# Split products of the dense stages issued one half of the tokens after the other

## The chip, the core and the metric

One core of a Trainium2 chip runs the whole kernel in one launch. The metric is device time in microseconds, the median over runs. TensorE multiplies and writes PSUM, which has 8 banks of 512 float32 per partition; ScalarE, VectorE and the DMA queues (issued by SyncE and ScalarE) work beside it.

## The reference, cut to what matters

One step of a network with two layers over 640 tokens (512 latent, 128 context) and a model width of 1024. All weights are float32. The dense products are these:

```python
def swiglu(h, w_in, w_out):
    gate, up = jnp.split(h @ w_in, 2, axis=-1)
    return (jax.nn.silu(gate) * up) @ w_out
...
    proj = h @ w_in                                   # even_mixer, layer 0
...
    out = jnp.concatenate([ya, yb], axis=-1) @ w_out  # even_mixer
...
    z, xbc, dt_raw = split_last(h @ w_in, ODD_COLS)   # odd_mixer, layer 1
...
    return y @ w_out, jnp.stack(st, 1)                # odd_mixer
...
def block(x, mods, nw, fw_in, fw_out, mixer, params, init_state):
    sh1, sc1, g1, sh2, sc2, g2 = mods
    h = rms_norm(x, nw[0]) * (1 + sc1) + sh1
    out, state = mixer(h, init_state, *params)
    x = x + g1 * out
    h = rms_norm(x, nw[1]) * (1 + sc2) + sh2
    x = x + g2 * swiglu(h, fw_in, fw_out)
    return x, state
```

Between them stand the recurrent mixers (mLSTM, RWKV-7, SSD), which the change doesn't touch.

## The kernel before

Features lie on the 128 partitions and tokens in the free dimension, so an activation is 8, 16 or 22 tiles of 128 x 640. Stages follow one another with a fence between them. A dense stage goes over output tiles of 128 features. For each, SyncE fetches a block of weights into one of four slots of `ring`; ScalarE rounds it to a high part and VectorE makes the low part (`high_of`, L286, and `low_of`, L289, both into `w_split`); TensorE does the *unit*, `unit_split`; then ScalarE or VectorE reads the result out of PSUM.

A unit works on an output tile (or, for long sums, on a part of one: 8 + 8 + 6 tiles of k in the ffn output, 8 + 8 in the output of layer 1). Float32 accuracy comes from three products for each tile k of the sum: high weights with high activations, high with low, low with high. Each is done for the 320 tokens of the left half and the 320 of the right half, and the two halves of the result lie in two neighbouring banks (`bank[:, 2 * pr + b, ...]`). So a unit has 8 x 3 x 2 = 48 products, all on L280. In the order before, `for b in range(2)` is innermost: left, right, left, right. In the ffn input, the right half has two more columns, 322, that carry the shift of the norm (`more=2`).

What orders the work around a unit:

- `low_done`: the low part of its weights (VectorE). The ffn input has four places in `w_split`, the other stages two, so that their weights are split while the unit before runs.
- `psum_free`: its pair of banks has been read. There are two or three pairs in turn.
- `rhs_done`: in the first unit of a stage (in each part of the first output tile, where an output tile has several) the activations themselves are still being split. TensorE then waits before each k until VectorE has made the low part of tile k (L301, in the ffn input L1957, in the output of layer 1 L1803).
- `at_k={4: summed}`: in unit 1 of the ffn input, the row sums of the norm (L1894) are issued ahead of k = 4. They wait for `ad_s`, VectorE's additions of the squares (L1965). Behind unit 1 stands L1903, which spreads the factors over the partitions. In the output of layer 1 the same two steps are L1775, behind unit 3, and L1780, behind unit 4.
- The last product of a unit increments `unit_done`, for which the reader of its result, the next splitting of weights and the next fetch wait.

The stages that use `unit_split` are the input of layer 0 (32 units, `stage_even_in`), the output of layer 0 (8, `stage_out`), in each layer the ffn input (44, `stage_ffn_in`) and the ffn output (24, `stage_out`), and the output of layer 1 (16, `stage_od_out`). Layer 1's input projection has its own code, at L2336, between the steps of the SSD.

Of the kernel before, what the change touches and what calls it, by code (L numbers as in the profile page):

```python
# [113 lines left out]
def _build(ctx, nc, a, outs):  # L114
# [150 lines left out]
    def unit_split(ws, pr, kt, high, low, v, low_done, first=True, last=True, rhs_done=None, more=0, at_k={}):  # L265


        pe = eng_of["pe"]
        pe.wait_ge(*low_done)
        if first:  # L270
            pe.wait_ge(psum_free[pr], v + 1)
        for k in range(kt):
            st, en = first and k == 0, last and k == kt - 1
            if k in at_k:
                at_k[k]()
            if rhs_done is not None:
                pe.wait_ge(rhs_done[0], rhs_done[1] + k + 1)
            for n, (w, r) in enumerate(((0, high), (0, low), (1, high))):
                for b in range(2):
                    mm = E.matmul(bank[:, 2 * pr + b, 0:HT + more * b], w_split[:, ws, w, k, :],  # L280
                                  r(k)[:, b * HT:(b + 1) * HT + more * b],
                                  start=st and n == 0, stop=en and n == 2)
        mm.then_inc(unit_done, 1)
# [270 lines left out]
    def stage_even_in(h, qk, vo, pb, gates):  # L554
# [31 lines left out]
        def pe(pe):  # L586
            v = v0 // 2
            for s in range(4):
                unit_split(2 + s % 2, s % 2, KD, narrow_high, narrow_low, v + s // 2, (wl_s, s + 1),
                           rhs_done=(hl_s, 0) if s == 0 else None)  # L590
            with pe.Fori(0, NU // 4 - 1) as i:
                for s in range(4):
                    unit_split(2 + s % 2, s % 2, KD, narrow_high, narrow_low, i * 2 + (v + 2 + s // 2),
                               (wl_s, i * 4 + (s + 5)))
# [1061 lines left out]
    def stage_out(rhs, w, split, gate_at, high=wide_high, low=wide_low):  # L1656
# [23 lines left out]
        def pe(pe):  # L1680
            for n in range(nu):
                o, m = n // len(split), n % len(split)
                unit_split(2 + n % 2, o % 2, split[m], lambda k, k1=k0[m]: high(k1 + k),
                           lambda k, k1=k0[m]: low(k1 + k), v0 // 2 + o // 2, (wl_s, w0 + n + 1),
                           m == 0, m == len(split) - 1, (rl_s, r0 + k0[m]) if o == 0 else None)
            with pe.Fori(0, nt - 1) as i:
                for n in range(nu):
                    o, m = n // len(split), n % len(split)
                    unit_split(2 + n % 2, o % 2, split[m], lambda k, k1=k0[m]: high(k1 + k),
                               lambda k, k1=k0[m]: low(k1 + k), i * (per // 2) + (v0 // 2 + per // 2 + o // 2),  # L1690
                               (wl_s, i * nu + (w0 + nu + n + 1)), m == 0, m == len(split) - 1)
# [1074 lines left out]
```

## Time and profile before

| | us |
|---|---|
| median of 3 runs | 2652.67 |
| lowest, highest | 2648.54, 2654.41 |
| span of the profiled execution | 2647.9 |
| TensorE busy, of the span | 2386.4 (90%) |
| VectorE busy, of the span | 1324.0 (50%) |
| ScalarE busy, of the span | 889.9 (34%) |

The page gives no other time of the profiled execution than its span, from the first to the last instruction; the time of a run also holds what lies around it. Matmuls overlap in the records: one that lasts 0.31 us is followed by the next after 0.15 us, so the pace is read from starts and counts, not from the durations. A row of the chain with "x528" gives both at once.

### The profile page before, as it was taken

Reading aid. Unit: us, or ns where it says so; the run is one execution under the profiler, and the core shown is the slowest. Engines: PE = TensorE matmul, PEld = TensorE weight load, DVE = VectorE, ACT = ScalarE, POOL = GpSimd, SP = SyncE. Lnnn points to the kernel's source line nnn. Section 1 sums busy time; section 2 is a strip of 40 time slices with the busy share of each in tenths; the row PEclk is TensorE's granted clock in tenths of the full one; section 3 lists DMA queues with packets and bytes.
Section 4 is the critical chain, followed back from the end, with each engine's and each line's share of the span. In section 5 each row is a group of like instructions: output and inputs, shape, how many; then the busy total and the mean of one; then the engine's idle time right before and its main releaser. Section 6 shows DMA issues by size and latency. Waiting matters only on the chain.

```text
span 2647.9 us, 51570 instructions
## 1 busy us (share of the span) xinstructions
PE 2386.4 (90%) x21477; PEld 2221.2 (84%) x21477; DVE 1324.0 (50%) x2484; ACT 889.9 (34%) x1805; POOL 0.2 (0%) x4
## 2 busy tenths in 40 slices
PE   3899898788997899999995899999986989999998
PEld 1899876378886899999993888888875989999997
DVE  2544235456656443334225477788886353333422
ACT  1432312333333322223113465655664132222312
POOL 0000000000000000000000000000000000000000
PEclk7899868699999999999997999999998999999999
DMA  6122224400000222222224433333354222222222
GB/s 223 48 72 79 88 82 160 135 3 7 3 3 14 64 72 72 79 73 61 74 58 174 113 99 95 102 98 97 97 163 132 72 64 73 79 74 72 66 72 78
DMA packets 319610, 217.82 MB, mean 82 GB/s; under 512 B 11656, under 2 KB 304918, under 8 KB 318998
## 3 DMA queue, kind: packets, MB, share of 16 engines
q1 hardware_dynamic: 261088, 180.18, 22.6%
q10 hardware_dynamic: 58294, 34.41, 4.4%
q8 instruction: 166, 2.72, 0.4%
q14 instruction: 62, 0.51, 0.1%
HBM read 206.27 MB, written 8.29 MB: 81 GB/s over the span
## 4 chain that ended last, share of the span: by engine, by line
PE 79%; DVE 13%; ACT 3%; DMA 2%; issue 2%; ACTq 1%; DVEq 0%; SPq 0%
PE bank L280 49%; PE bank L2336 11%; PE bank L1304 2%; PE bank L424 1%; DMA ring<-in_mod_w_dram 1%; PE bank L2371 1%; DVE arena L1544 1%; PE bank L1403 1%; PE bank L2375 1%; DVE ring_low L2429 1%; PE bank L1421 1%; DVE arena L1546 1%; PE bank L827 1%; PE bank L826 1%; PE bank L846 1%
## 5 line engine op out<-in xcount | busy, mean ns | idle before, releaser
L289 DVE TENSOR_TENSOR w_split<-ring,w_split 128x1024 fp32r<-128x1024 f32 (+1 forms) x192 | 230.7, 1203 | 655.4 <-ACT w_split L286 655.2
L280 PE MATMUL bank<-shifted_high,w_split 128*128 128x320 f32 (+1 forms) x2816 | 538.3, 313 | 10.5 <-DVE shifted_low L1957 10.5
L280 PEld LDWEIGHTS bank<-shifted_high,w_split 128*128 128x128 f32 x2816 | 448.3, 190 | 11.0 <-issue 11.0
L286 ACT ACTIVATE w_split<-ring 128x1024 fp32r<-128x1024 f32 (+1 forms) x192 | 199.6, 1041 | 697.7 <-PE bank L280 342.9
L280 PE MATMUL bank<-wide_high,w_split 128*128 128x320 f32 x1920 | 370.3, 313 | 29.5 <-DVE wide_low L1803 13.2
L280 PEld LDWEIGHTS bank<-wide_high,w_split 128*128 128x128 f32 x1920 | 306.8, 191 | 34.1 <-issue 23.5
L280 PE MATMUL bank<-shifted_low,w_split 128*128 128x320 f32 (+1 forms) x1408 | 323.2, 311 | 0.0
L280 PE MATMUL bank<-narrow_high,w_split 128*128 128x320 f32 x1280 | 243.4, 312 | 19.3 <-DVE narrow_low L301 16.9
L280 PEld LDWEIGHTS bank<-shifted_low,w_split 128*128 128x128 f32 x1408 | 241.0, 191 | 0.0
L280 PE MATMUL bank<-wide_low,w_split 128*128 128x320 f32 x960 | 221.3, 312 | 0.0
L280 PEld LDWEIGHTS bank<-narrow_high,w_split 128*128 128x128 f32 x1280 | 203.6, 190 | 20.0 <-issue 17.4
L2336 PE MATMUL bank<-x_high,pair_high 128*128 128x320 f32 x768 | 185.3, 323 | 24.8 <-DVE ring_low L2429 24.7
L2336 PE MATMUL bank<-narrow_low,pair_high 128*128 128x320 f32 x768 | 176.2, 311 | 0.0
L2336 PE MATMUL bank<-x_high,ring_low 128*128 128x320 f32 x768 | 174.9, 308 | 0.0
L280 PEld LDWEIGHTS bank<-wide_low,w_split 128*128 128x128 f32 x960 | 163.4, 191 | 0.0
L2336 PEld LDWEIGHTS bank<-x_high,pair_high 128*128 128x128 f32 x768 | 128.1, 191 | 33.0 <-DVE ring_low L2429 20.8
L1304 PE MATMUL bank<-arena 64*64 64x64 f32 x3520 | 132.1, 223 | 23.7 <-DVE arena L1544 16.2
L1304 PEld LDWEIGHTS bank<-arena 64*64 64x64 f32 x3520 | 116.2, 136 | 39.1 <-DVE arena L1544 31.5
L280 PE MATMUL bank<-narrow_low,w_split 128*128 128x320 f32 x640 | 147.3, 311 | 0.0
L2261 ACT ACTIVATE arena<-arena 128x128 f32<-128x128 f32 x320 | 102.2, 390 | 120.8 <-DVE arena L2423 114.3
L2336 PEld LDWEIGHTS bank<-x_high,ring_low 128*128 128x128 f32 x768 | 129.9, 190 | 0.0
L2336 PEld LDWEIGHTS bank<-narrow_low,pair_high 128*128 128x128 f32 x768 | 129.8, 190 | 0.0
(415 smaller groups left out, 3172.1 us busy)
## 6 DMA issues: line engine op xcount, KB each, us to landing
ring<-in_mod_w_dram SPq DMA_DIRECT2D x96, 512.0 KB, 5.0
ring<-in_ffn_w_in_dram SPq DMA_DIRECT2D x88, 512.0 KB, 3.7
ring<-in_od_w_in_dram SPq DMA_DIRECT2D x48, 512.0 KB, 4.1
arena<-cumulative_decays ACTq DMA_DIRECT2D x80, 256.0 KB, 3.6
ring<-in_ev_w_in_dram SPq DMA_DIRECT2D x32, 512.0 KB, 3.8
ring<-in_ffn_w_out_dram SPq DMA_DIRECT2D x32, 512.0 KB, 3.8
ring<-in_od_w_out_dram SPq DMA_DIRECT2D x16, 512.0 KB, 4.0
ring<-in_ffn_w_out_dram SPq DMA_DIRECT2D x16, 384.0 KB, 3.3
```

The costliest lines, as they stand in the source:

```text
L280: mm = E.matmul(bank[:, 2 * pr + b, 0:HT + more * b], w_split[:, ws, w, k, :], r(k)[:, b * HT:(b + 1) * HT + more * b], start=st and n == ...
L286: return A.activation(w_split[:, ws, 0, 0:kt], ring[:, s, 0:kt], ACT.Copy)
L289: return V.tensor_tensor(w_split[:, ws, 1, 0:kt], ring[:, s, 0:kt], w_split[:, ws, 0, 0:kt].bitcast(F32), ALU.subtract)
L424: mm = E.matmul(acc[32 * j:32 * j + 32], cs_T[:, k, :], w[:, 256 * j:256 * j + 256], start=(k == 0), stop=(k == KD - 1))
L826: E.matmul(bank[:, 0, h * P:(h + 1) * P], sel, rrow[0:20, d, :], start=True, stop=False)
L827: mm = E.matmul(bank[:, 0, h * P:(h + 1) * P], ident, bigm[:, d, :], start=False, stop=True)
L846: mm = E.matmul(bank[:, 2, h * P:(h + 1) * P], qk[:, 4 + h, pchunk(c)], qk[:, h, pchunk(c)], start=True, stop=True)
L1304: mm = E.matmul(out[h, j, :], lhs[h, j, :], rhs[h, j, :], start=start, stop=stop)
L1403: mm = E.matmul(gcol(d, j)[h], bb[h, d, j, :], pri[p][h, d, j, :], start=True, stop=True)
L1421: mm = E.matmul(gcol(d, j)[h], kb[h, d, j, :], pri[p][h, d, j, :], start=True, stop=True)
L2261: ins = A.activation(ee[place[n]][:, hh, :], ee[place[n]][:, hh, :], ACT.Exp, bias=lnb[:, c, bass.ds(at(g, 4, 32 * d + hh), 1)])
L2336: mm = E.matmul(twin[pr][:, b, :], wt[:, k, :], r[:, k, b * HT:(b + 1) * HT], start=k == 0 and j == 0, stop=k == KD - 1 and j == 2)
```

## The change

The loop over the two halves of the tokens is moved from the inside of the unit to its outside. All products of the left half (every k, three each) now go into one bank, then all of the right half into the other. The waits on `rhs_done` and the call in `at_k` stay at their k, in the left pass only. The products, their operands, the count of instructions, and all that the other engines do are as before; each output element adds up its products in the same order. The projection at L2336 is left as it is.

```diff
         if first:
             pe.wait_ge(psum_free[pr], v + 1)
-        for k in range(kt):
-            st, en = first and k == 0, last and k == kt - 1
-            if k in at_k:
-                at_k[k]()
-            if rhs_done is not None:
-                pe.wait_ge(rhs_done[0], rhs_done[1] + k + 1)
-            for n, (w, r) in enumerate(((0, high), (0, low), (1, high))):
-                for b in range(2):
+        for b in range(2):
+            for k in range(kt):
+                st, en = first and k == 0, last and k == kt - 1
+                if b == 0 and k in at_k:
+                    at_k[k]()
+                if b == 0 and rhs_done is not None:
+                    pe.wait_ge(rhs_done[0], rhs_done[1] + k + 1)
+                for n, (w, r) in enumerate(((0, high), (0, low), (1, high))):
                     mm = E.matmul(bank[:, 2 * pr + b, 0:HT + more * b], w_split[:, ws, w, k, :],
                                   r(k)[:, b * HT:(b + 1) * HT + more * b],
                                   start=st and n == 0, stop=en and n == 2)
```

TensorE, the end of unit 0 of `stage_od_out`, before (`wide_rhs_low` is the wait for a low tile of the activations, `wide_w_low` the one for the weights of the next unit):

```order
L280 MATMUL bank<-wide_high,w_split 128x320 [waits wide_rhs_low]
L280 MATMUL bank<-wide_high,w_split 128x320
L280 MATMUL bank<-wide_low,w_split 128x320 x2
L280 MATMUL bank<-wide_high,w_split 128x320 x2
L280 MATMUL bank<-wide_high,w_split 128x320 [waits wide_rhs_low]
```

Each wait is followed by six products. And now, the last waits of a first unit and what follows:

```order
L280 MATMUL bank<-wide_high,w_split 128x320 [waits wide_rhs_low]
L280 MATMUL bank<-wide_low,w_split 128x320
L280 MATMUL bank<-wide_high,w_split 128x320
L280 MATMUL bank<-wide_high,w_split 128x320 [waits wide_rhs_low]
L280 MATMUL bank<-wide_low,w_split 128x320
L280 MATMUL bank<-wide_high,w_split 128x320 x2
L280 MATMUL bank<-wide_low,w_split 128x320
```

A wait is followed by three products, and the last one by the rest of its three and then the whole right half.

TensorE, unit 1 of the ffn input around the row sums (`norm_added` is VectorE's last addition, `norm_diagonal` its factors), before:

```order
L1894 MATMUL bank<-const,rstd 128x1 [waits norm_added]
L1894 MATMUL bank<-const,rstd 128x1 x4
L280 MATMUL bank<-shifted_high,w_split 128x320
L280 MATMUL bank<-shifted_high,w_split 128x322
L280 MATMUL bank<-shifted_low,w_split 128x320
L280 MATMUL bank<-shifted_low,w_split 128x322
L280 MATMUL bank<-shifted_high,w_split 128x320
```

and now:

```order
L280 MATMUL bank<-shifted_high,w_split 128x320 [waits psum_free1,narrow_w_low]
L280 MATMUL bank<-shifted_low,w_split 128x320
L280 MATMUL bank<-shifted_high,w_split 128x320 x2
L280 MATMUL bank<-shifted_low,w_split 128x320
L280 MATMUL bank<-shifted_high,w_split 128x320 x2
L280 MATMUL bank<-shifted_low,w_split 128x320
L280 MATMUL bank<-shifted_high,w_split 128x320 x2
L280 MATMUL bank<-shifted_low,w_split 128x320
L280 MATMUL bank<-shifted_high,w_split 128x320
L1894 MATMUL bank<-const,rstd 128x1 [waits norm_added]
```

The row sums moved from behind the first 24 products of unit 1 to behind its first 12, so 36 of its products, not 24, stand between L1894 and L1903. On the other engines and queues nothing moves.

## Rows read from the trace of the kernel before

**Rows 1.** The page's first line, and of its part 4 the chain by line.

```profile
span 2647.9 us, 51570 instructions
...
PE bank L280 49%; PE bank L2336 11%; PE bank L1304 2%; PE bank L424 1%; DMA ring<-in_mod_w_dram 1%; PE bank L2371 1%; DVE arena L1544 1%; PE bank L1403 1%; PE bank L2375 1%; DVE ring_low L2429 1%; PE bank L1421 1%; DVE arena L1546 1%; PE bank L827 1%; PE bank L826 1%; PE bank L846 1%
```

**Rows 2.** The chain in order of time: start us, us, what.

```profile
930.22 298.78 PE bank L280 x2016
...
1234.60 80.43 PE bank L280 x528
...
1317.37 77.72 PE bank L280 x528
...
2061.57 77.45 PE bank L280 x528
...
2550.77 79.26 PE bank L280 x528
```

**Rows 3.** Busy time by stretch; the first row names the columns.

```profile
core 0: us, PE busy (x) PEld busy (x) DVE busy (x) ACT busy (x) POOL busy (x), PEclk, DMA share, GB/s
848.00:875.00 27.00, 26.71 (x182) 26.45 (x180) 8.89 (x16) 3.93 (x5) 0.00 (x0) 1.00 0.21 59
...
930.00:1229.00 299.00, 298.99 (x2018) 298.72 (x2017) 109.24 (x169) 64.55 (x84) 0.00 (x0) 1.00 0.26 74
...
2551.00:2555.00 4.00, 4.00 (x18) 4.00 (x18) 0.85 (x1) 0.00 (x0) 0.00 (x0) 0.57 0.19 58
```

**Rows 4.** Timeline, TensorE, stage_dt: start us, us, engine line op, count, idle before.

```profile
1423.45 1.02 PE L2048 MATMUL bank<-arena 128*64 128x512 f32 x2
1424.31 0.38 PE L2049 MATMUL bank<-arena 128*64 128x128 f32 x2
1424.53 1.02 PE L2048 MATMUL bank<-arena 128*64 128x512 f32 x2
```

**Rows 5.** Timeline, output of layer 0, TensorE and VectorE.

```profile
843.86 5.96 DVE L301 TENSOR_TENSOR narrow_low<-arena,narrow_high 128x640 fp32r<-128x640 f32 x8
...
844.83 0.87 PE L280 MATMUL bank<-narrow_high,w_split 128*128 128x320 f32 x2 [4.87 <-DVE narrow_low L301]
...
846.03 1.27 PE L280 MATMUL bank<-narrow_high,w_split 128*128 128x320 f32 x4
847.10 0.73 PE L280 MATMUL bank<-narrow_low,w_split 128*128 128x320 f32 x2
```

**Rows 6.** Timeline, input of layer 0, and VectorE at the first ffn output.

```profile
80.56 5.97 DVE L301 TENSOR_TENSOR narrow_low<-arena,narrow_high 128x640 fp32r<-128x640 f32 x8
...
81.52 0.87 PE L280 MATMUL bank<-narrow_high,w_split 128*128 128x320 f32 x2 [12.05 <-DVE narrow_low L301]
...
1233.63 5.97 DVE L301 TENSOR_TENSOR wide_low<-arena,wide_high 128x640 fp32r<-128x640 f32 x8
```

**Rows 7.** Timeline, first ffn input, and the row sums of the second.

```profile
909.18 7.49 DVE L1957 SCALAR_TENSOR_TENSOR shifted_low<-x,amp,shifted_high 128x512 fp32r<-128x512 f32 x16
...
918.65 5.48 DVE L1965 TENSOR_TENSOR rstd<-rstd,arena 128x640 f32<-128x640 f32 x6
...
924.18 1.28 PE L1894 MATMUL bank<-const,rstd 128*128 128x1 f32 x10 [0.21 <-DVE rstd L1965]
...
2158.56 1.28 PE L1894 MATMUL bank<-const,rstd 128*128 128x1 f32 x10 [1.20 <-DVE rstd L1965]
```

**Rows 8.** Timeline, TensorE, output of layer 1.

```profile
2034.69 0.56 PE L280 MATMUL bank<-wide_high,w_split 128*128 128x320 f32 x2 [0.20 <-DVE wide_low L1803]
...
2036.04 0.56 PE L280 MATMUL bank<-wide_high,w_split 128*128 128x320 f32 x2 [0.19 <-DVE wide_low L1803]
...
2036.73 1.16 PE L280 MATMUL bank<-wide_high,w_split 128*128 128x320 f32 x4
...
2044.18 1.15 PE L280 MATMUL bank<-wide_high,w_split 128*128 128x320 f32 x4
...
2052.01 1.28 PE L1775 MATMUL bank<-const,rstd 128*128 128x1 f32 x10
```

## The prediction, made before the changed kernel ran

> **What bounds the kernel now.** Read the page's head and its chain first [rows 1]: of a span of 2647.9 us, 49% of the chain is one line, L280, the product in `unit_split`. It issues 9024 products: 192 units, 176 of them with 8 tiles in k and so 48 products, 16 with 6 tiles and 36 products. Next the longest pieces of the chain [rows 2]: in the dense stages the chain stays on TensorE for hundreds of microseconds without a break, 2016 products in 298.78 us, 528 in 77.45 us. That is 0.1482 us for one product in the ffn input stage, where half of them have 322 columns, and 0.1467 us with 320 columns everywhere. The granted clock of such stretches is 1.00, the 2.4 GHz level [rows 3]. So the dense stages are bound by TensorE's own pace, and ScalarE, VectorE and the weight loads from memory sit beside it. Only two things can change the time: the pace of one product, and the places where TensorE waits, which are the starts of these stages.
>
> **Part 1: the pace of a product.** The count stays at 9024, every product keeps its own weight load, and ScalarE, VectorE and SyncE have the same instructions. What changes is that 46 of 48 consecutive products (all but 2 of a unit, 8640 in all) now write the bank that the one before wrote, where each used to change bank. 320 columns at 2.4 GHz are 133.3 ns, so a product spends 13.3 ns more than its columns. The trace has no row of such split products kept in one bank. The nearest row is stage_dt's projection [rows 4], where two products of 512 columns go to bank 0, two of 128 to bank 1, and so on: 0.86 us from the first of a pair in bank 0 to the first in bank 1, 0.22 us for the pair in bank 1. That is 0.43 us for one of 512 and 0.11 us for one of 128; with a fixed part f and a price c per column, 512 c + f = 0.43 and 128 c + f = 0.11 give c = 0.833 ns and f = 3 ns. Every second step stays in its bank and every second one changes it, and between them they leave no more than those 3 ns each. The bounds of the unknown are therefore 0 to +3 ns on one side, and on the other the whole 13.3 ns if the change of bank were what they are spent on. I take 0, by that row.
>
> Here a rule of the Trainium skill speaks. With the clock at its lower level a split product takes 1.07 us for four, 0.267 us, its 320 columns at 1.2 GHz and nothing more [rows 5]; at the upper level 13.3 ns are left over [rows 2]. The Trainium skill, "TensorE: Matmul & The Clock Gate", section "Wait — 56ns, not 53.3ns?", says that back-to-back products start exactly their columns apart in the cold state and about 2.5 ns more once warm. The cold half agrees with the trace and the warm half doesn't: 10.8 ns of the 13.3 have no name on that page, and if they were the price of the bank change, the sum by it would be 8640 x 10.8 ns = 93 us less.
>
> **Part 2: the first units of a stage, where the right-hand sides are still being made.** The units with `rhs_done` wait before each k for VectorE's low part of tile k. Before, k brought 6 products; now it brings 3, and 24 more follow when the last k is there. Stage by stage:
>
> Input of layer 0 and ffn output, first unit [rows 6, 2]: VectorE makes 8 tiles in 5.97 us, (5.97 - 0.82) / 7 = 0.74 us apart. TensorE starts on them at 81.52 and 1234.60 at the lower clock, where 3 products are 0.80 us. So it doesn't catch up with VectorE even now, and the 48 products take the same time: 0 us, hidden by the low clock. The second and third unit of the ffn output have their tiles well ahead (8 more in 6 us, begun one unit early): 0 us. If the clock were up from the start, a stage would pay about 2.5 us; the rows exclude that here.
>
> Output of layer 0 [rows 5, 3]: start 844.83, tiles 0.74 us apart from 844.7, clock up from 848.1. By then 12 products are out in either order. Before, the other 36 take 36 x 0.147 = 5.3 us, to 853.4. Now TensorE reaches tile 7 at 849.9 and then has 27 products, 4.0 us: 853.9. **+0.5 us.** It stands on the path, since the chain goes on with this stage's units.
>
> Ffn input, twice [rows 7]. The tiles come 0.94 us apart (7.49 us for 8), so 0.80 us of work waits a little each time, and unit 0 ends some 0.7 us later, or 2 us if the clock rises later. That is covered: in unit 1 the product of the row sums (L1894) waits for VectorE's last addition, which ends at 918.65 + 5.48 = 924.13. TensorE was ready only just before (it starts at 924.18); in the second such stage it waited 1.20 us. But L1894 stands ahead of k = 4 in the left pass. Twelve products lie ahead of it in the unit now, not 24, so it is reached early, idles until the same 924.13, and 36 products follow it, not 24. VectorE isn't held up by TensorE before that, so the addition doesn't move. The spread of the factors (L1903) follows 12 x 0.1482 = 1.78 us later, and everything behind is bound by TensorE's pace. **+1.8 us, twice: +3.6 us.** Behind it nothing gives that back: 2016 products follow without a wait [rows 2].
>
> Output of layer 1, `stage_od_out` [rows 8]. Here a tile needs two ScalarE operations and comes every 1.35 us (2034.69, 2036.04), for 16 tiles and two units. Before, TensorE did 6 products and waited 0.2 us; after the last tile at 2036.04 it had 6 left. Unit 2 followed at 2037.3, held by its weights (the four products at 2036.73, the last two of unit 1 and the first two of unit 2, took 1.16 us where 0.75 is usual). Now it does 3, waits 0.8 us, and at 2036.04 has 27 left: 2036.04 + 0.11 for a restart + 27 x 0.1467 = 2040.1. Unit 2 starts 2.8 us late. Of this the small waits give back 0.4 us: the four products at 2044.18 took 1.15 us (a wait of 0.3 us for unit 3's weights) and 0.1 us stand ahead of L1775 at 2052.01. VectorE's next steps there don't depend on TensorE. Unit 0's delay is covered by the tiles of unit 1. **+2.4 us.**
>
> And the clock. In the four microseconds before 2036, TensorE will be working 0.44 us of every 1.35. I expect the granted clock to fall there and to be low while the 27 products run. A fall has a price in the trace: the same 528 products took 77.72 us at one turn boundary and 79.26 us at the other, after the same kind of idle time (1234.60 + 80.43 = 1315.0 to 1317.37), where the clock of 2551 to 2555 is 0.57 [rows 2, 3]. **+1.5 us**, bounds 0 and, for a fall that lasts twice as long, 3 us.
>
> **The sum.** 0 + 0.5 + 3.6 + 2.4 + 1.5 = 8.0 us. The profiled span of 2647.9 us would become 2655.9. The page gives that execution no time beside its span; the median of the runs is 2652.67 us, 4.8 us above it, and with the same 8.0 us it gives 2660.7 us.
>
> **Rivals.**
> (a) The starts cost less: the clock holds in the output of layer 1, and the wait for the sums is shortened by an earlier last addition. 0.5 + 3.6 + 2.4 = 6.5 us without the fall; if one of the ffn inputs or half of the layer 1 start is absorbed too, 3 to 5 us: about 2656.7. For it: TensorE had slack in all these places. Against it: the products behind the waits are counted, and the long pieces of the chain have no wait in which they could vanish.
> (b) The other side: the 13.3 ns are the change of bank. The place is L280's stream, the price 8640 x 13.3 ns = 115 us, so 2660.7 - 115 = 2546 us. It decides from 8.0 / 8640 = 0.9 ns per product, which would already cancel the loss, and 1.5 ns make the kernel faster by over 0.2%. Against it stand rows 4; for it, that nothing in the trace says what the 13.3 ns are. With the page's 10.8 ns (the Trainium skill, same section) it would be 2660.7 - 93 = 2568 us.
> (c) Adding into the bank just written costs something: at the bound of 3 ns, 8640 x 3 = 26 us, 2687 us. No row shows it, and the pairs in rows 4 speak against it.
> That the change doesn't do what it says is excluded by the order of the instructions: the waits and the banks are as described.
>
> **Chances.** Forecast, 6 to 11 us more: 0.70. Rival (a), 1 to 6 us: 0.17. Rival (b): 0.06. Rival (c): 0.05; the rest, 0.02, is for things I haven't thought of. A measurement of this kernel can tell about 0.2%, 5.3 us, from no change. Slower by over that: 0.68 of the forecast and 0.05 of (c), 0.73. Within it: 0.20, nearly all of (a) and a little of the forecast. Faster: 0.07, (b) and the rest. The range should leave out (b), and most of (c): 2654 to 2670 us. Its lower end is (a) with 1.3 us, its upper end takes the long fall of the clock (1.5 us more than the sum has), a clock that rises later in the layer 0 output (1.7 us) and some tenths of a nanosecond per product, and both have the 6 us in mind by which the three runs differ.
>
> **What would show it.** Steps: the pieces of 528 products stay at 77.5 us and those of 2016 near 298.8 us less what now lies elsewhere; L1894 shows an idle time of over 1 us before it in the first ffn input and over 2 us in the second, and 1.8 us more between it and L1903; unit 2 of the layer 1 output starts 4 us after the last low tile (5.5 us with the clock down), not 1.3; the clock of 2036 to 2040 is below 1. The forecast is wrong if a warm product takes anything but 0.1467 us: a tenth of a nanosecond is 0.9 us of the total.

## The result

The changed kernel takes 2656.38 us (median of 20 runs, 2647.35 to 2662.95), the kernel before 2652.56 us (median of 20, 2638.51 to 2657.60). The ratio is 1.0023, 95% interval 1.0013 to 1.0034: slower by 6 us, with an interval of 3 to 9 us (the two medians alone are 3.8 us apart, the means 5.3). The forecast was 2660.7 us and 8.0 us more, in a range of 2654 to 2670 us.

The profiled execution of the changed kernel (the page's first lines):

```profile
span 2651.6 us, 51570 instructions
...
PE 2388.4 (90%) x21477; PEld 2218.6 (84%) x21477; DVE 1324.0 (50%) x2484; ACT 890.0 (34%) x1805; POOL 0.2 (0%) x4
```

Its chain in order of time, the pieces that answer to [rows 2] (start us, us, what):

```profile
920.55 5.41 PE bank L280 x36
927.07 297.35 PE bank L280 x2016
...
1312.05 79.11 PE bank L280 x528
...
2036.23 18.31 PE bank L280 x123
...
2063.81 77.45 PE bank L280 x528
...
2170.14 297.37 PE bank L280 x2016
...
2555.84 77.72 PE bank L280 x528
```

Two things are to be seen here. The 528 products at 2063.81 take 77.45 us, to the hundredth what they took in [rows 2], although nearly all of them now follow one in the same bank. And the 2016 products of the ffn inputs take 297.35 and 297.37 us, not 298.78. That is 0.1475 us a product instead of 0.1482, a gain of 1.4 us in each ffn input that the prediction hadn't.

The timeline of TensorE in the two ffn inputs answers to [rows 7]:

```profile
919.28 1.28 PE L1894 MATMUL bank<-const,rstd 128*128 128x1 f32 x10 [1.41 <-DVE rstd L1965]
...
925.80 1.27 PE L1903 MATMUL bank<-rstd,const 128*128 128x128 f32 x10
...
2160.77 1.52 PE L1894 MATMUL bank<-const,rstd 128*128 128x1 f32 x10 [1.43 <-DVE rstd L1965]
...
2168.87 1.27 PE L1903 MATMUL bank<-rstd,const 128*128 128x128 f32 x10
```

L1894 now waits 1.41 us where TensorE came almost in time before, and L1903 follows 6.52 us after it. The piece of 36 products between them takes 5.41 us. In the other ffn input it takes 6.74 us: the clock was down there for a while, behind the wait.

In the output of layer 1, answering to [rows 8]:

```profile
2034.89 0.42 PE L280 MATMUL bank<-wide_high,w_split 128*128 128x320 f32 x1 [0.64 <-DVE wide_low L1803]
...
2036.23 0.42 PE L280 MATMUL bank<-wide_high,w_split 128*128 128x320 f32 x1 [0.64 <-DVE wide_low L1803]
...
2054.38 1.17 PE L1775 MATMUL bank<-const,rstd 128*128 128x1 f32 x10
...
2036.00:2040.00 4.00, 3.77 (x25) 3.77 (x26) 3.73 (x5) 0.21 (x1) 0.00 (x0) 1.00 0.00 0
```

The last low tile of the right-hand sides is ready at 2036.2. The chain shows 123 products behind it without a break, the 27 that are left of unit 1 and the 48 each of units 2 and 3: TensorE has become late for everything, where before it was held three times. The clock of 2036 to 2040 is 1.00. So it didn't fall.

Stage by stage, from the start of the first product to that of the last, us:

| stage | before | after | other profiles, old order | other profiles, new order |
|---|---|---|---|---|
| input of layer 0 | 227.66 | 227.22 | 226.5 to 227.7 | 227.2 to 227.7 |
| output of layer 0 | 60.36 | 61.08 | 60.6 to 61.1 | 60.9 to 61.3 |
| ffn input, layer 0 | 318.34 | 318.66 | 318.32 | |
| ffn output, layer 0 | 160.18 | 160.83 | 160.3 to 161.2 | 161.0 to 161.5 |
| output of layer 1 | 123.73 | 125.77 | 123.72 to 123.74 | 125.76 to 125.77, once 127.06 |
| ffn input, layer 1 | 318.36 | 320.25 | 318.32 | |
| ffn output, layer 1 | 160.73 | 160.14 | 160.3 to 161.4 | 161.0 to 161.3 |

(The two right columns are of the experiments below without added products, each counted by the order that its first units have in that stage; for the ffn inputs only the one experiment that leaves them wholly as they were.) The dense stages together are 4.6 us longer in this pair of profiles, the spans 3.7 us. A difference of two spans is a poor witness here. The part from the input to the output of layer 0, with no line changed in it, takes between 523.8 and 537.3 us from profile to profile, so the sum below rests on stages and on ratios of many runs.

### The profile page after: what moved, and what is told of

It reads as the page before. It is cut to its first block, busy times and chain, and to the rows that moved or that the text cites. A ratio compares the mean times of both kernels' runs of the same rounds, so it can differ in the third digit from the quotient of the medians.

```text
span 2651.6 us, 51570 instructions
## 1 busy us (share of the span) xinstructions
PE 2388.4 (90%) x21477; PEld 2218.6 (84%) x21477; DVE 1324.0 (50%) x2484; ACT 890.0 (34%) x1805; POOL 0.2 (0%) x4
## 4 chain that ended last, share of the span: by engine, by line
PE 79%; DVE 13%; ACT 3%; DMA 2%; issue 2%; ACTq 1%; DVEq 0%; SPq 0%
PE bank L280 50%; PE bank L2336 11%; PE bank L1304 2%; PE bank L424 1%; DMA ring<-in_mod_w_dram 1%; PE bank L2371 1%; DVE arena L1544 1%; PE bank L1403 1%; PE bank L2375 1%; DVE ring_low L2429 1%; PE bank L1421 1%; DVE arena L1546 1%; PE bank L827 1%; PE bank L826 1%; PE bank L846 1%
## 5 line engine op out<-in xcount | busy, mean ns | idle before, releaser
L280 PE MATMUL bank<-shifted_high,w_split 128*128 128x320 f32 (+1 forms) x2816 | 630.6, 312 | 11.6 <-DVE shifted_low L1957 11.6
L280 PEld LDWEIGHTS bank<-shifted_high,w_split 128*128 128x128 f32 x2816 | 475.3, 189 | 14.8 <-issue 11.0
L280 PE MATMUL bank<-wide_high,w_split 128*128 128x320 f32 x1920 | 436.3, 313 | 28.1 <-DVE wide_low L1803 12.0
L280 PE MATMUL bank<-shifted_low,w_split 128*128 128x320 f32 (+1 forms) x1408 | 436.5, 310 | 0.0
L280 PEld LDWEIGHTS bank<-wide_high,w_split 128*128 128x128 f32 x1920 | 328.5, 191 | 33.5 <-issue 20.9
L280 PE MATMUL bank<-narrow_high,w_split 128*128 128x320 f32 x1280 | 285.9, 312 | 19.3 <-DVE narrow_low L301 16.9
L280 PE MATMUL bank<-wide_low,w_split 128*128 128x320 f32 x960 | 299.5, 312 | 0.0
L280 PEld LDWEIGHTS bank<-shifted_low,w_split 128*128 128x128 f32 x1408 | 267.9, 190 | 0.0
L280 PEld LDWEIGHTS bank<-narrow_high,w_split 128*128 128x128 f32 x1280 | 217.2, 190 | 20.0 <-issue 17.4
L2336 PE MATMUL bank<-x_high,pair_high 128*128 128x320 f32 x768 | 186.4, 324 | 24.7 <-DVE ring_low L2429 24.6
L280 PE MATMUL bank<-narrow_low,w_split 128*128 128x320 f32 x640 | 199.5, 312 | 0.0
L280 PEld LDWEIGHTS bank<-wide_low,w_split 128*128 128x128 f32 x960 | 183.9, 192 | 0.0
L2336 PE MATMUL bank<-narrow_low,pair_high 128*128 128x320 f32 x768 | 177.3, 313 | 0.0
L2336 PE MATMUL bank<-x_high,ring_low 128*128 128x320 f32 x768 | 175.7, 310 | 0.0
L2336 PEld LDWEIGHTS bank<-x_high,pair_high 128*128 128x128 f32 x768 | 128.8, 192 | 33.0 <-DVE ring_low L2429 20.8
L2336 PEld LDWEIGHTS bank<-x_high,ring_low 128*128 128x128 f32 x768 | 131.0, 191 | 0.0
L2336 PEld LDWEIGHTS bank<-narrow_low,pair_high 128*128 128x128 f32 x768 | 130.9, 192 | 0.0
```

The lines of the kernel that those rows point to most:

```text
L2336: mm = E.matmul(twin[pr][:, b, :], wt[:, k, :], r[:, k, b * HT:(b + 1) * HT], start=k == 0 and j == 0, stop=k == KD - 1 and j == 2)
```

## The experiments

The theory: the loss sits in the units in which TensorE meets a wait (for activations, for the row sums), because more products stand behind that wait than before; the pace of the stream is another matter. The rivals: the pace itself, for the bank; or a loss spread over everything.

### Only the first units in the new order

```diff
+        outer = rhs_done is not None or bool(at_k)
-        for b in range(2):
-            for k in range(kt):
...
+        for b, k, n in halves_outside if outer else halves_inside:
```

`halves_outside` is the changed kernel's order of the products of a unit, `halves_inside` that of the kernel before.

> Only the units that wait for their activations (rhs_done) and unit 1 of the ffn input (at_k) have the halves outside; all other units keep them alternating. Theory: all of the loss sits in these units, so this kernel is slower than the one before by 0.5 (output of layer 0) + 2 x 1.8 (row sums of the ffn inputs) + 2.4 (output of layer 1) = 6.5 us, up to 1.7 us more for each fall of the clock in a wait, and the 2016 products after each ffn input's start take 298.8 us as before (0.1482 us each). Rival: the loss is spread over the stream or comes from elsewhere; then it is within 2 us of before.

Measured: ratio 1.0019, interval 1.0007 to 1.0031, 12 runs against 35: 5 us. Its chain, and the clock in the output of layer 1 (the columns are those of [rows 3]):

```profile
933.54 298.76 PE bank L282 x2016
...
2041.95 19.60 PE bank L282 x123
...
2175.61 298.76 PE bank L282 x2016
...
2036.00:2040.00 4.00, 3.33 (x21) 2.81 (x20) 2.61 (x4) 4.00 (x7) 0.00 (x0) 1.00 0.47 134
2042.00:2046.00 4.00, 4.00 (x19) 4.00 (x20) 3.69 (x5) 0.00 (x0) 0.00 (x0) 0.64 0.00 0
```

The 2016 products take the 298.8 us of the old order, and the starts cost what they cost in the changed kernel: 14 of the 192 units are reordered here, and the loss is all there. A loss spread over the stream is excluded. In this profile the clock did fall in the output of layer 1, to 0.64 in 2042 to 2046, and the 123 products took 19.60 us instead of 18.31: the fall that the prediction had in its sum exists, at 1.3 us, in one profile of seven with this order.

### Only the later units in the new order

```diff
+        outer = rhs_done is None and not at_k
```

> The reverse: the units that wait for their activations and unit 1 of the ffn input keep the halves alternating, all later units have them outside. Theory: no loss at the starts, and only what the changed kernel's trace shows in the ffn inputs, 2016 products in 297.35 instead of 298.78 us, twice: 2.9 us faster than before, ratio 0.9989. The unit ends of the starts stand as before: 1.3 us from the last low tile to unit 2 in the output of layer 1. Rival: the two orders are the same in the stream and the 1.4 us are lost elsewhere, within 0.5 us of before.

Measured: ratio 0.9985, interval 0.9971 to 0.9999: 4 us faster, 2.9 us expected. Its chain:

```profile
917.95 297.34 PE bank L282 x2016
...
2036.18 7.30 PE bank L282 x48
...
2052.98 77.45 PE bank L282 x528
...
2156.00 297.35 PE bank L282 x2016
```

The 297.34 us are the changed kernel's, and unit 3 of the layer 1 output waits for its weights as before (the piece of 48 products stands alone, 7.30 us). So the change is two changes: 178 of the 192 units gain 2.9 us together, and the other 14 lose more than that.

### The row sums back behind 24 products

```diff
-                if b == 0 and k in at_k:
+                if b == 1 and k in at_k:
...
-                           rhs_done=(hl_s, h0) if n == 0 else None, more=2, at_k={4: summed} if n == 1 else {})
+                           rhs_done=(hl_s, h0) if n == 0 else None, more=2, at_k={0: summed} if n == 1 else {})
```

> The changed kernel with one thing undone: the row sums (L1894) are issued behind 24 products of unit 1 again, between its left and its right half, instead of behind 12. Theory: the 1.78 us of each ffn input come back, so 3.6 us less than the changed kernel; between the end of L1894 and L1903 stand 24 products, 3.6 us, not 36. Against before: 0.5 + 2.4 - 2.9 = 0 us, within 1.5 us for falls of the clock. Rival: the wait isn't what costs, then it is as slow as the changed kernel, 4 to 6 us above before.

Measured: ratio 1.0004, interval 0.9994 to 1.0015. Its chain around the first ffn input's row sums:

```profile
917.01 7.81 PE bank L280 x51
925.83 3.66 PE bank L280 x24
930.61 297.36 PE bank L280 x2016
```

Between L1894 and L1903 stand 24 products and 3.66 us again, and the ffn inputs take 317.04 and 317.02 us, against 318.66 and 320.25 in the changed kernel. The moved call is worth 1.6 us in the first. In the second the 3.2 us are 1.7 of the same and 1.5 of the fall of the clock behind L1894, which this kernel's profile doesn't have. The medians of the two kernels are 3.6 us apart, and their intervals just overlap; the durations of the stages carry the verdict.

### Only the output of layer 1 in the new order

```diff
+        outer = halves
...
-                           (rl_s, r0 + KD * m) if o == 0 else None)
+                           (rl_s, r0 + KD * m) if o == 0 else None, halves=True)
```

> Only the output of layer 1 (16 units) has the halves outside. Theory: unit 2 starts 4.0 us after the last low tile, not 1.3, and the kernel is 2.4 us slower than before, or 3.9 us if the clock falls while the 27 products run; in the changed kernel's profile it didn't fall. Rival: the small waits of the stage take all of it, under 0.5 us.

Measured: ratio 1.0005, interval 0.9993 to 1.0018; the medians are 2652.71 and 2649.88 us. By runs alone this is unclear. The stage says it: 125.76 us against 123.73, in each of the profiles, and the chain shows the same 123 products in one piece.

```profile
2037.58 18.31 PE bank L282 x123
...
2065.15 77.45 PE bank L282 x528
```

The loss is 2.03 us, not 2.4. Counted from the first product of the stage, unit 2 starts at 22.35 us in the kernel before and at 25.13 in the changed one, so it is 2.8 us late, as forecast. Unit 3 is then 2.4 us late (29.80 and 32.17) and unit 4 2.1 us (38.18 and 40.24): the waits of the old order for unit 3's weights and at L1775 gave back 0.7 us, of which the prediction had counted 0.4.

### 320 columns in both halves of the ffn inputs

Two kernels, one in each order and one run of each, so only the durations of stages are read. The two columns of the shift are not computed, so the result is not the reference's; the time is that of a stream of equal products.

```diff
-                           rhs_done=(hl_s, h0) if n == 0 else None, more=2, at_k={4: summed} if n == 1 else {})
+                           rhs_done=(hl_s, h0) if n == 0 else None, more=0, at_k={4: summed} if n == 1 else {})
...
-                V.tensor_copy(shift[:, i % 2, e, :], bank[:, 2 * (n % 3) + 1, HT:HT + 2])
+                V.tensor_copy(shift[:, i % 2, e, :], bank[:, 2 * (n % 3) + 1, HT - 2:HT])
```

> The kernel before, with 320 instead of 322 columns in the right half of the ffn inputs: the two columns of the shift are left out, and VectorE copies two other columns in their place. It asks why the stream of the ffn inputs took 0.1482 us a product in the old order and 0.1475 us in the new one. Theory: the alternation of 320 and 322 columns costs it; with 320 everywhere a product takes 0.1467 us, as in all other stages, and the 2016 products 295.7 us. Rival: something else in the ffn inputs (rows of 642 elements, four places of weights, traffic of the other engines) costs it; then they stay above 297 us.

> The changed kernel with the same left out: 320 columns in both halves of the ffn inputs. Theory: 2016 products in 295.7 us, the same as in the old order, so that the order itself is worth nothing where all products have 320 columns; the gain of 1.43 us per ffn input belongs to 320 next to 322. Rival: the new order is faster in this stage by 0.7 ns a product for its banks; then 1.4 us stay between this kernel and the one before with 320 columns.

Measured, old order and new order:

```profile
926.90 297.37 PE bank L280 x2016
```

```profile
929.64 295.19 PE bank L280 x2016
```

The theory fell. With equal products the old order takes 297.37 us and the new one 295.19, and the difference is larger than with the shift (2.2 against 1.4 us), not gone. Two columns more in half of the products cost 1.4 us in the old order and 2.2 in the new one. The 295.19 us are 0.1464 us a product, even less than the 0.1467 of the other stages. In the output of layer 1 the two orders agree to 0.01 us in 528 products, and in the input of layer 0 both take 0.1467 us a product. So what differs belongs to this stage, and isn't the column count.

### Rows of 656 elements in the ffn inputs

Again one kernel in each order, and one run of each.

```diff
-    WB = KD * (T + 2)
+    WB = KD * (T + 16)
...
-    shifted_low = over_arena("shifted_low", 0, [P, KD, T + 2])
+    shifted_low = over_arena("shifted_low", 0, [P, KD, T + 16])
```

> The kernel before, with the rows of the ffn input's activations (shifted_high, shifted_low) 656 elements apart instead of 642, so that every tile begins at a multiple of 64 bytes, as in all other stages; nothing else differs. It asks why old and new order differ in the ffn inputs alone. Theory: the step of 642 elements costs the alternating order 0.7 to 1.1 ns a product; with 656 the two orders take the same, 2016 products in 297.4 us or less. Rival: the rows don't matter and the old order stays at 298.8 us.

> The changed kernel with rows of 656 elements. Theory: the new order doesn't care where the rows begin, or gains no more than the old one: 2016 products in 297.4 us, equal to the old order with 656. Rival: 1.4 us stay between them, then the order itself, with two different column counts in one unit or with this stage's weights, is what counts.

Measured, old order and new order:

```profile
920.76 297.90 PE bank L280 x2016
```

```profile
934.64 297.09 PE bank L280 x2016
```

The old order gains 0.9 us from rows that begin at multiples of 64 bytes, the new one 0.3, and 0.8 of the 1.4 us between them stay. Where the activations lie has a part in the pace of these products, and it isn't the whole cause. The rest is open; the four places of the weights in `w_split`, where the other stages have two, weren't varied.

### TensorE kept busy ahead of the dense starts

The prediction put the cost of the new order at 0 in the input of layer 0 and in the ffn outputs, because the low clock made TensorE slower there than VectorE. These two kernels take the low clock away, in the old and in the new order.

```diff
+    def keep_busy(n):
+        for _ in range(n):
+            E.matmul(bank[:, 7, 0:P], ident, ident, start=True, stop=True)
...
             v = v0 // 2
+            keep_busy(7)
...
         def pe(pe):
+            keep_busy(14)
             for n in range(nu):
```

and `keep_busy(9)` behind the last unit of the ffn input.

> The kernel before, with idle TensorE kept at work ahead of the dense stages whose starts ran at the lower clock: products of the identity into an unused bank, 7 ahead of the input of layer 0, 14 ahead of the output of layer 0 and of both ffn outputs, 9 behind both ffn inputs. It tests that the low clock, not VectorE, sets the time of these starts, and so hides the new order there. Theory: with the clock up, the first units end with VectorE's last tile plus 6 products: 1.5 us less in the input of layer 0, 2.5 in the output of layer 0, 4 in each ffn output, 10 to 12 us less in all, ratio 0.996. Rival: the clock doesn't rise with these products or the stages are held by something else, within 2 us of before.

> The changed kernel with the same products of the identity. Theory: the cover of the low clock is gone, and the new order pays at these starts what it doesn't pay without them: 27 products behind the last tile instead of 6, 3.1 us more in the input and in the output of layer 0. In the ffn outputs the second and third unit have their tiles late too, and pay about 3 us in all more than the old order. So this kernel is some 9 us above the old order with the same products, plus the 4 to 6 us of the changed kernel: 13 to 17 us. Rival: the starts are hidden by something else than the clock; then the two stay 4 to 6 us apart.

Measured: 0.9953 (0.9935 to 0.9970) in the old order, 1.0016 (0.9999 to 1.0032) in the new one; medians 2637.70 and 2653.29 us, 15.6 us apart. At the first ffn output, old order (timeline of TensorE, the first two rows are the added products, 9 and 14 of them, each in two records; then the window with its clock, then the chain):

```profile
1219.14 2.17 PE L267 MATMUL bank<-const 128*128 128x128 f32 x18
1221.60 3.36 PE L267 MATMUL bank<-const 128*128 128x128 f32 x28 [0.29 <-DVEq L223]
1224.91 0.53 PE L284 MATMUL bank<-wide_high,w_split 128*128 128x320 f32 x2
...
1224.00:1228.00 4.00, 4.00 (x30) 3.89 (x29) 4.00 (x7) 4.00 (x7) 0.00 (x0) 1.00 0.00 0
...
1224.96 77.64 PE bank L284 x528
...
1304.94 77.72 PE bank L284 x528
...
2460.22 77.64 PE bank L284 x528
```

and new order, the chain's pieces of the two ffn outputs, the window at the start of the first, and the one behind the idle time at its turn boundary, where the loop over the output tiles starts its next turn:

```profile
1232.00:1236.00 4.00, 3.91 (x21) 2.61 (x19) 4.00 (x7) 4.00 (x7) 0.00 (x0) 1.00 0.00 0
...
1315.00:1319.00 4.00, 4.00 (x19) 4.00 (x18) 0.65 (x1) 0.00 (x0) 0.00 (x0) 0.57 0.09 25
...
1237.58 74.64 PE bank L284 x507
...
1314.56 79.26 PE bank L284 x528
...
2474.20 74.64 PE bank L284 x507
```

The clock is 1.00 from the first product in both. The ffn outputs take 157.43 us each in the old order and 160.98 and 160.84 in the new one, where without the added products the same two orders were alike, 160 to 161 us. Of these 3.5 us, 2.0 belong to the start. In the first ffn output the first 528 products end 77.69 us behind the first of all in the old order (1224.96 + 77.64, from 1224.91) and 79.69 us in the new one (1237.58 + 74.64, from 1232.53). The first unit takes 7.12 us and 9.12 us, and it does so in the output of layer 0 and in the second ffn output too. The other 1.5 us are the fall of the clock at the turn boundary, 79.26 us for 528 products instead of 77.72. They aren't the order's: this fall stands in 7 of the 8 ffn outputs that run wholly in the old order without added products, and once in the kernel of the next section.

So the cover was real: with the clock up, the new order pays 2.0 us at such a start. That is less than the 3.1 us expected, because with the clock up six products take 0.88 us and a tile 0.74, so the old order doesn't end 6 products behind the last tile but after its own 48 products. In the input of layer 0 the new order pays 1.0 us (226.16 and 227.21), since seven products were too few there and TensorE still began at the lower clock (0.67 and 0.62 in the first four microseconds).

The cover was not whole, though. Without the added products the first unit of an ffn output takes 8.4 to 9.9 us in the old order and 9.1 to 9.8 in the new one (ten places each), in the input of layer 0 8.4 to 9.6 and 9.1 to 9.6 (five each). In none of them is the new order under the 9.12 us that it takes with the clock up, and the old one is, wherever the clock rises early. The means are 0.2 to 0.3 us apart, in a scatter of about 0.5.

The 15.6 us between the medians hold some luck as well: of the 12.8 us by which the dense stages of the two profiles differ, 3 are, on balance, falls of the clock that strike one profile and not the other.

### Both gains in one kernel

The later units in the new order, the first units in the old one, and the added products.

> The units that wait for activations and unit 1 of the ffn input alternate the halves, all later units have them outside, and the products of the identity keep TensorE at work ahead of the dense starts. Theory: the two gains add up, 12 us (ratio 0.9953) of the busy starts and 3 to 4 us of the later units (ratio 0.9985): ratio 0.994, 15 us faster than before. Rival: with the clock up, the later units' gain is lost in a wait for VectorE, then it is as the old order with the same products, 0.995.

Measured: ratio 0.9948, interval 0.9929 to 0.9968, median 2635.97 us against 2650.50. It is faster than both kernels. Its two ffn outputs differ by the fall at the turn boundary alone (chain):

```profile
1306.53 79.26 PE bank L286 x528
...
2536.96 77.73 PE bank L286 x528
```

Against the old order with the same added products the step is too small for these intervals; the ffn inputs show it, 316.91 and 316.90 us against 318.34 and 318.35.

## Why the prediction was right, point by point

The measured 2656.38 us lie in the range, near its lower end, and almost on the 2656.7 us that the prediction gave for rival (a). The 6 us of the ratio stand at the border between the forecast (6 to 11) and that rival (1 to 6). So that the number fits is in part luck, and the terms have to be taken one by one.

**What bounds the kernel**: right. The stream of L280 at the upper clock, the starts of its stages and falls of the clock account for the difference as far as the stages show it.

**The pace of a product, 0**: right where the row it leaned on applies, and the term was mis-sized for the ffn inputs, -2.9 us. Outside the ffn inputs a product takes 0.1467 us in either order, so the change of bank is worth nothing (to 0.01 us in 528). The 0 was right there, but rows 4 were a weak witness for it. A plain float32 product leaves two records: the loop of 8 products at L2048 has 16. So the "two products of 512 columns" are one, of 0.86 us, and even by the record it takes 0.83 ns a column at a granted clock of 1.00 (1422 to 1428), nearly twice the 0.46 of L280. It is another kind of product and shows nothing of the 13.3 ns. Rival (b), with the 13.3 ns, is excluded, and rival (c) too. The Trainium skill, "TensorE: Matmul & The Clock Gate", section "Wait — 56ns, not 53.3ns?", has about 2.5 ns over the columns for a warm product; the 13.3 ns here are the same in one bank and in two, so the other 10.8 ns aren't the bank's, and no run here says whose they are. Each of these products loads its own weights, in every run, so the load remains an untested candidate. What the prediction overlooked stood in its own rows: one column more on average makes 0.1471 us out of 0.1467 at 2.4 GHz, and the ffn inputs took 0.1482. The nanosecond left over was a sign that something else is at work there, on which the order could act.

**Input of layer 0 and ffn outputs, 0**: right in mechanism, and a little too low. The low clock does hide the new order there, as the busy pair shows, but it rises within the first unit, and the means suggest 0.2 to 0.3 us in each of the three stages. With the clock up the price is 2.0 us in an ffn output, where the prediction put 2.5.

**Output of layer 0, +0.5 us**: 0.7 us in the pair of profiles, 0.4 us between the means of five profiles in each order.

**Ffn inputs, +1.8 us twice**: right in mechanism and size. The piece between the row sums and L1903 went from 3.66 to 5.41 us. The wait ahead of L1894 was 1.41 us in the first (over 1 forecast) and 1.43 in the second (over 2 forecast). They are alike because unit 0 takes 10.45 to 10.50 us in the new order in every profile, wherever the clock rises: the tiles set it. In the kernel before it took 9.91 us in the first and 8.94 in the second, so it ends 0.6 and 1.5 us later now, and both are covered by the wait, as the prediction had said.

**Output of layer 1, +2.4 us**: 2.03 us. The late start of unit 2 is as forecast, and the small waits behind it were undercounted.

**The clock, +1.5 us**: the step that failed. TensorE did work only a third of the time ahead of 2036, but the granted clock held in six of seven profiles with this order. Where it fell, it cost 1.3 us. As a mean that is 0.2 us. A fall did hit the changed kernel, behind another of its waits, L1894 in layer 1: 36 products in 6.74 us and not 5.41. Such a fall stands behind L1894 in 3 of the 10 ffn inputs with the call in this place and in 1 of the 16 others; at 1.5 us each that is an estimate of 0.7 us for both ffn inputs together.

With the measured terms, 0.4 + 3.5 + 2.0 - 2.9 = 3.0 us. The falls of the clock add an estimated 0.9 us (0.2 and 0.7), and the incomplete cover of three starts some 0.8, if its means can be trusted: 4.7 us, within the measured interval of 3 to 9 us and between the 3.8 us of the medians and the 5.3 of the means. So the sign, the places and the size of the loss at the starts are as forecast, and the 8.0 us were too many for two reasons: a gain of 2.9 us left out, and a fall of the clock put in at one place for sure that came in one profile of seven. In its clock and its size the result lies between the forecast and rival (a), but nothing was absorbed at the starts, as that rival had it.

## What to carry to other kernels

When a loop is turned inside out, the stream is rarely where it shows: look for the waits that sit inside the loop and count what stands behind each of them before and after, since that count times the pace of one instruction is the price. If only part of the instances meet a wait, keep the old order in those and take the new one in the rest. And a start that costs next to nothing because the engine's clock is low there will cost as soon as something else raises the clock. Where two profiles differ in a stage, look for a fall of the clock in one of them before giving the difference to the change.

## What the runs showed of the hardware

- Products of the same form (320 columns) took 0.1467 us in the other stages and, in the ffn inputs, 0.1475 us in the old order and 0.1464 in the new one. The single steps there, between 140 and 156 ns, repeat from unit to unit within a nanosecond; where the rows of activations begin has a part in it (298.78 to 297.90 us for 2016 products in the old order), and so has the order (297.37 to 295.19 us with equal columns).
- With the lower clock at the starts of the dense stages taken away, by 67 small products of the identity in idle time, the old order was 0.47% faster, 12 us (8 to 17). The stages of the two profiles show 7.5 us of it: 1.5 in the input of layer 0, 2.7 and 3.3 in the ffn outputs. The rest lies between them, where the profiles scatter by more.
- The turn boundary of the ffn outputs, with 2.4 us of idle TensorE, is followed by a fall of the granted clock in 18 of 20 places without the added products (in [rows 3] the mark of it is the 0.57 of 2551 to 2555). With them it was in none of two places in the old order, in both in the new one and in one of two in the kernel with both gains. It costs 1.5 us (79.26 us for 528 products against 77.72), as much as a whole term of this prediction.
